# Tokens normalised by quarters and blocks, memory rounded straight from its tokens, loads reordered, and the second layer's raw pairs loaded as places get free

### What is the reference?

```python
def rmsnorm(x, g):
    y = x * lax.rsqrt(jnp.mean(x * x, axis=-1, keepdims=True) + EPS)
    return y * g

def project_mem(mem, g, w):                       # mem (1, 256, 1024)
    mk, mv = split_cols(rmsnorm(mem, g) @ w, (MEM_W, MEM_W))
    ...

for i in range(DEPTH):                            # two layers
    hp = rmsnorm(xp, pre_norm[i])                 # xp (1, 512, 1024)
    mk_p, mv_p = project_mem(mem_prompt, mem_norm[i], w_mem_kv[i])
    # layer 0: stick-breaking attention, 12 heads; layer 1: sliding window, 24 heads
    q_p, k_p, v_p, qm_p, z_p = split_cols(hp @ w_in[i], widths)
    ...
    xp = xp + rmsnorm(gate_out(o_p, om_p, z_p, w_out[i]), post_norm[i])
```

### Which lines change?

Memory tokens: ScalarE multiplies them by the gain and rounds them in one step, VectorE computes the rest from the tokens and the gain; the buffer `mem_gained` is gone. Input tokens: they are loaded in quarters with weight tiles in between; each quarter is squared by ScalarE, summed by VectorE in plain additions, and multiplied by its gain (quarters 0 and 1 by ScalarE, 2 and 3 by VectorE); the scaling by the root, the rounding and the rest then go by blocks of 128 tokens, and the values wait for their block alone. On prompt cores VectorE takes over from GpSimd the split of tile 7. Second layer: three places more on prompt cores (17 for 14), two on core 7 (12 for 10), for raw pairs, listed with the order in which they are filled; those in `u` are requested with the third last tile of the first layer, those in the ring as soon as the second layer's memory keys and values have used it.

```diff
--- before.py
+++ after.py
...
-            self.once = 0
-            self.raw_ring = 10
+            self.raw_order = [("h", 0), ("h", 1), ("h", 2), ("h", 3), ("u", 0), ("u", 1), ("in", 2), ("hi", 2), ("in", 0), ("hi", 0),
+                              ("in", 1), ("hi", 1)]
...
-            self.once = 2
+            self.early_raw = [T_HEAD + 14, T_HEAD + 18, T_HEAD + 22] + [T_OUT0 + 2 * EARLY_OUT + 2 * i for i in range(1, 5)]
+            self.raw_order = [("first", 0), ("first", 1), ("top", 0), ("h", 0), ("h", 1), ("h", 2), ("h", 3), ("u", 0), ("u", 1),
+                              ("u", 2), ("in", 2), ("hi", 2), ("in", 0), ("hi", 0), ("in", 1), ("hi", 1), ("v", 0)]
             self.mem_again = T_OUT0 + 2 * EARLY_OUT
-            self.raw_ring = 12
             self.when = {"s": [2, 3, 5, 7], "t": [4, 5, 7, 8], "v": [5, 6, 8, 9]}
...
-        self.vector_lo = [w for w in range(1, RING_TILES, 2) if w >= T_OUT0 + LEAD or w < (T_HEAD if past else RING)]
+        self.tok_lo_before = (0, 2 + self.vblocks)
+        self.vector_lo = [w for w in range(1, RING_TILES, 2) if w >= T_OUT0 + LEAD or w < (T_HEAD if past else T_V)]
         self.sb_cols = max(c + q1 - q0 for c, q0, q1 in self.blocks)
...
 
-    mem_gained = place("mem_gained", [KT, MEM], v_at + KT * MEM * 4)
...
-    raw_at = [first1 + i * UNIT for i in range(2)] if sh.once else []
-    raw_at += [h_at + i * UNIT for i in range(4)] + [ring_at + i * UNIT for i in range(3)] + [w_hi_at + i * UNIT for i in range(3)]
-    if sh.once:
+    raw_at = {("h", i): h_at + i * UNIT for i in range(4)}
+    raw_at |= {("in", i): ring_at + i * UNIT for i in range(3)} | {("hi", i): w_hi_at + i * UNIT for i in range(3)}
+    raw_at |= {("u", i): u_at + i * UNIT for i in range(2 if sh.past else 3)}
+    assert u_at + (2 if sh.past else 3) * UNIT <= work
+    if not sh.past:
         assert work + 4 * (2 * NK + 7 * NQ + 3 * SB) <= first1
-        raw_at += [u_at + 4 * (UT * NO + 2 * 2 * 512), v_at + 4 * sh.streams * SWT * KEYS]
-        assert raw_at[-1] + UNIT <= u_at and raw_at[-2] + UNIT <= top[0]
-    w1 = [place(f"w1_{i}", [RING1_UNIT, KT, P], at) for i, at in enumerate(raw_at)]
+        raw_at |= {("first", i): first1 + i * UNIT for i in range(2)}
+        raw_at |= {("top", 0): end0, ("v", 0): v_at + 4 * sh.streams * SWT * KEYS}
+        assert raw_at["v", 0] + UNIT <= u_at
+    w1 = [place(f"w1_{i}", [RING1_UNIT, KT, P], raw_at[name]) for i, name in enumerate(sh.raw_order)]
+
+
+    again = [i for i, (name, _) in enumerate(sh.raw_order) if name in ("h", "in", "hi", "v")]
+    once = len(w1) - len(again)
 
     def slot1(p):
 
-        turn, i = divmod(p - sh.once, sh.raw_ring)
-        return (p, 0) if p < sh.once else (sh.once + i, turn)
+        if p < len(w1):
+            return p, 0
+        turn, i = divmod(p - len(w1), len(again))
+        return again[i], turn + 1
+
+    def before_in_slot(p):
+
+        return again[p - len(w1)] if p < len(w1) + len(again) else p - len(again)
...
 
-        def load_mem():
-            for half in range(2):
-                ks = slice(half * KT // 2, (half + 1) * KT // 2)
-                sp.dma_start(mt[:, ks, :], a["mem"][:, ks, :]).then_inc(S(f"mem_in{half}"), 16)
+        def load_mem_half(half):
+            ks = slice(half * KT // 2, (half + 1) * KT // 2)
+            sp.dma_start(mt[:, ks, :], a["mem"][:, ks, :]).then_inc(S(f"mem_in{half}"), 16)
+
+        def load_x(q):
+            ks = slice(q * KT // 4, (q + 1) * KT // 4)
+            sp.dma_start(x_tok[:, ks, :], a["x"][:, ks, 0:NK]).then_inc(S(f"x_in{q}"), 16)
 
         sp.dma_start(gains[:, :, :, :], a["gains"].rearrange("p (c l k) -> p c l k", c=3, l=2)).then_inc(S("gains_in"), 16)
-        load_mem()
+        load_mem_half(0)
         load_tile(0)
+        load_mem_half(1)
         load_tile(1)
+        load_x(0)
+        load_tile(2)
         for dst, src in ((consts[:, :], a["consts"]), (sink[:, :], a["sink"]), (bt[0:NBUCKET, :], a["buckets"]), (rb[0:NBUCKET, :], a["rel_bias"])):
             sp.dma_start(dst, src).then_inc(S("consts_in"), 16)
-        sp.dma_start(x_tok[:, :, :], a["x"][:, :, 0:NK]).then_inc(S("x_in"), 16)
-        for w in range(2, LEAD):
-            load_tile(w)
+        load_x(1)
+        load_tile(3)
+        load_tile(4)
+        load_x(2)
+        load_tile(5)
+        load_x(3)
 
         def load_past_mem(l):
...
-        for w in range(LEAD, RING_TILES):
-            if w == T_V:
+        for w in range(RING, RING_TILES):
+            if w == T_V + RING:
                 sp.dma_start(mask_in[:, :], a["sb_mask"]).then_inc(S("masks_in"), 16)
                 sp.dma_start(key_mask[:, :], a["key_mask"]).then_inc(S("masks_in"), 16)
...
                 load_raw(sh.early_raw.index(w))
-        for n in range(len(sh.early_raw), PAIRS):
-            if n >= sh.raw_ring + sh.once:
-
-                pair_used(sp, n - sh.raw_ring)
-            elif n == len(sh.early_raw):
-
-                projected(sp, ("mv", 1, MT - 1, 1))
+            if w == RING_TILES - 3:
+
+                for n in range(len(sh.early_raw), len(w1)):
+                    if sh.raw_order[n][0] == "u":
+                        load_raw(n)
+        for n in range(sh.raw_order.index(("in", 2)), PAIRS):
+            if n >= len(w1):
+
+                pair_used(sp, before_in_slot(n))
+            else:
+                freed = {("in", 2): ("mk", 1, MH - 1), ("in", 0): ("mv", 1, MT - 1, 0), ("in", 1): ("mv", 1, MT - 1, 1)}
+                if sh.raw_order[n] in freed:
+                    projected(sp, freed[sh.raw_order[n]])
             load_raw(n)
...
         for n, _ in enumerate(mem_project(0)):
-            if n == 0:
+            if n == 1:
 
                 pe.wait_ge(S("consts_in"), 16 * 4)
                 mm(ps[0:SWH, O_BANK, 0:REL], rb[0:NBUCKET, 0:SWH], bt[0:NBUCKET, :], True).then_inc(S("bias_ready"), 1)
                 pe.wait_ge(S("sq_summed"), 1)
-                mm(ps[:, NORM_BANK, 0:MEM], ones, rs[:, 0:MEM], True)
+                mm(ps[:, NORM_BANK, 0:MEM], ones, rs_mem[:, 0:MEM], True)
                 for t in range(MT):
-                    i = mm(ps[:, NORM_BANK, MEM + t:MEM + t + 1], rs[:, t * P:(t + 1) * P], ones[:, 0:1], False)
+                    i = mm(ps[:, NORM_BANK, MEM + t:MEM + t + 1], rs_mem[:, t * P:(t + 1) * P], ones[:, 0:1], False)
                 i.then_inc(S("sum_done"), 1)
-            if n == 2:
+            if n == 5:
                 pe.wait_ge(S("ln_done"), 1)
                 norm_sum(1, NK)
-        pe.wait_ge(S("tok_lo"), 4)
 
         def head_values(g):
             s = weight_pair(t_value(g))
             for t in range(sh.vblocks):
+                if g == 0:
+
+                    pe.wait_ge(S("tok_lo"), 2 + t + 1)
                 values(("v", g, t), (h[:, :, 0, :], h[:, :, 1, :]), slice(t * P, (t + 1) * P), P, s)
 
...
-        round_tokens(0, mh_hi, mem_gained)
+            dst = ln if dst is None else dst
+            A(dst[:, 0:cols], ln[:, 0:cols], ACT.Exp, scale=-0.5).then_inc(S("rstd_done"), 1)
+
+        def round_mem(l, half):
+
+            act.wait_ge(S(f"mem_in{half}"), 16 * (l + 1))
+            for k in range(half * KT // 2, (half + 1) * KT // 2):
+                i = A(mh_hi[:, k, :], mt[:, k, :], ACT.Copy, scale=gains[:, 2, l, k:k + 1])
+            i.then_inc(S("tok_hi"), 1)
+
+        def square_x(q):
+
+            ks = slice(q * KT // 4, (q + 1) * KT // 4)
+            act.wait_ge(S(f"x_in{q}"), 16)
+            squares(x_sq[:, ks, :], x_tok[:, ks, :])
+
+        def gain_x(q):
+            act.wait_ge(S("sq_done"), 1 + q + 1)
+            for k in range(q * KT // 4, (q + 1) * KT // 4):
+                i = A(x_tok[:, k, :], x_tok[:, k, :], ACT.Copy, scale=gains[:, 0, 0, k:k + 1])
+            i.then_inc(S("x_gained"), 1)
+
+        act.wait_ge(S("consts_r"), 1)
+        A(eps[:, :], eps[:, :], ACT.Copy).then_inc(S("consts_r"), 1)
+        act.wait_ge(S("gains_in"), 16)
+        round_mem(0, 0)
         split_hi(0)
-        for half in range(2):
-            act.wait_ge(S(f"mem_in{half}"), 16)
-        squares(0, mem_sq[:, :, :], mt[:, :, :])
+        round_mem(0, 1)
+        squares(mem_sq[:, :, :], mt[:, :, :])
         split_hi(1)
-
-        act.wait_ge(S("x_in"), 16)
-        squares(1, x_sq[:, 0:KT // 2, :], x_tok[:, 0:KT // 2, :])
-        act.wait_ge(S("consts_r"), 1)
+        square_x(0)
+        gain_x(0)
+        split_hi(2)
+        act.wait_ge(S("consts_r"), 2)
         rstd(0, MEM + MT, rs_mem)
-        for w in range(2, RING):
-            split_hi(w)
-        rstd(1, NK)
-        split_hi(RING)
-        split_hi(RING + 1)
-        round_tokens(1, h[:, :, 0, :], x_tok)
+        square_x(1)
+        gain_x(1)
+        split_hi(3)
+        split_hi(4)
+        square_x(2)
+        split_hi(5)
+        square_x(3)
+        split_hi(6)
+
+        rstd(1, NK, rs, ps[:, NORM_BANK, :])
+        split_hi(7)
+        for t in range(sh.vblocks):
+
+            act.wait_ge(S("tok_scaled"), t + 1)
```

(185 more changed lines are left out.)

8 lines of the change are left out of this document (4 added, 4 removed).

### Where does the old version spend its time?

The page is one execution under the profiler, slowest core; times in us unless marked ns, Lnnn a source line. Parts: engine busy times, 40 slices in busy tenths (PEclk is TensorE's granted clock), DMA queues, the critical chain, the costliest instruction groups (busy, mean ns, idle before and its releaser), DMA issues.

```text
span 514.5 us, 8477 instructions; the slowest of 8 cores (497.8 to 514.5 us)
## 1 busy us (share of the span) xinstructions
PE 445.4 (87%) x3054; PEld 404.8 (79%) x3054; DVE 278.8 (54%) x467; ACT 177.7 (35%) x272; POOL 189.0 (37%) x79
## 2 busy tenths in 40 slices
PE   0773999996999799999999999989939999799960
PEld 0673999996799699999999999989939897466640
DVE  2796211149631756677776666674667913534312
ACT  2556022123310644544445554433363100223300
POOL 0159735447700755444445555553343000000000
PEclk9987899999799899999999999998978999989995
DMA  6983222269213653363533344468973069999931
GB/s 163 319 268 118 81 88 83 83 203 246 84 38 96 168 157 106 105 206 110 184 111 103 120 127 125 126 143 294 313 272 124 2 189 311 308 307 336 332 131 26
DMA packets 29536, 86.27 MB, mean 168 GB/s; under 512 B 5304, under 2 KB 9968, under 8 KB 29360
## 3 DMA queue, kind: packets, MB, share of 16 engines
q1 hardware_dynamic: 29488, 85.66, 53.9%
HBM read 82.18 MB, written 4.64 MB: 169 GB/s over the span
## 4 chain that ended last, share of the span: by engine, by line
PE 62%; DMA 15%; DVE 11%; SPq 5%; issue 4%; ACT 1%; POOL 0%; DVEq 0%; ACTq 0%; POOLq 0%
PE ps L653 61%; DMA prompt_w<-weights 9%; DMA prompt_w_in<-weights 3%; SPq L534 3%; DMA prompt_x_tok<-x 3%; DVE prompt_rstd L1251 2%; DVE prompt_u L1417 1%; DVE prompt_mem_silu L1374 1%; DVE prompt_sig L1372 1%; DVE prompt_mem_p L1373 1%; DVE prompt_mem_p L1372 1%; SPq L503 1%; PE ps L656 1%; DVE prompt_sig L1373 1%; DVE prompt_yT L1255 0%
## 5 line engine op out<-in xcount | busy, mean ns | idle before, releaser
L635 POOL TENSOR_TENSOR prompt_w_lo<-prompt_w_in,prompt_w_hi 128x1024 fp32r<-128x1024 f32 x75 | 188.8, 2541 | 210.2 <-ACT prompt_w_hi L1065 128.1
L653 PE MATMUL ps<-prompt_h,prompt_w_hi 128*128 128x384 f32 (+1 forms) x448 | 137.1, 379 | 4.2 <-DVE prompt_mem_q L1354 2.6
L1065 ACT ACTIVATE prompt_w_hi<-prompt_w_in 128x1024 fp32r<-128x1024 f32 x88 | 91.0, 1051 | 84.3 <-DMA prompt_w_in<-weights 84.1
L653 PE MATMUL ps<-prompt_h,prompt_w_lo 128*128 128x192 f32 (+1 forms) x352 | 102.5, 291 | 0.0
L653 PEld LDWEIGHTS ps<-prompt_h,prompt_w_hi 128*128 128x128 f32 x448 | 84.8, 192 | 12.3 <-issue 4.6
L653 PEld LDWEIGHTS ps<-prompt_h,prompt_w_lo 128*128 128x128 f32 x352 | 67.5, 192 | 4.5
L653 PE MATMUL ps<-prompt_w_hi,prompt_h 128*128 128x256 f32 x384 | 69.5, 283 | 0.0
L653 PEld LDWEIGHTS ps<-prompt_w_hi,prompt_h 128*128 128x128 f32 x384 | 60.0, 192 | 0.4 <-issue 0.4
L653 PE MATMUL ps<-prompt_w_lo,prompt_h 128*128 128x256 f32 x192 | 54.3, 283 | 0.0
L653 PE MATMUL ps<-prompt_u,prompt_w_hi 128*128 128x384 f32 x128 | 40.6, 385 | 11.2 <-DVE prompt_w_lo L1284 6.9
L653 PE MATMUL ps<-prompt_w,prompt_h 128*64 128x256 f32 (+4 forms) x320 | 37.4, 370 | 4.6 <-DMA prompt_w<-weights 4.5
(11 more groups left out here) (171 smaller groups left out, 696.0 us busy)
## 6 DMA issues: line engine op xcount, KB each, us to landing
prompt_w_in<-weights SPq DMA_DIRECT2D x88, 512.0 KB, 4.7
prompt_w<-weights SPq DMA_DIRECT2D x26, 1024.0 KB, 18.8
prompt_mem_tok<-mem SPq DMA_DIRECT2D x4, 512.0 KB, 6.6
prompt_x_tok<-x SPq DMA_DIRECT2D x1, 2048.0 KB, 14.6
bias_full<-bias_rows SPq DMA_DIRECT2D x1, 1152.0 KB
prompt_bias<-bias_full SPq DMA_DIRECT2D x2, 576.0 KB, 13.9
out_mk<-prompt_mem_kT SPq DMA_DIRECT2D x2, 512.0 KB, 13.3
out_mv<-prompt_mem_v SPq DMA_DIRECT2D x2, 512.0 KB, 15.0
```

Source lines behind the costliest of these rows:

```text
L635: G.tensor_tensor(w_lo[:, s, :, :], w_in[:, s, :, :], w_hi[:, s, :, :].bitcast(F32), ALU.subtract).then_inc(S("w_lo_done"), 1)
L653: return nc.tensor.matmul(out, lhs, rhs, start=start, stop=True, skip_group_check=True)
L1065: A(w_hi[:, w % RING, :, :], w_in[:, w % RING, :, :], ACT.Copy).then_inc(S("w_hi_done"), 1)
```

### How long did it take before?

| | us |
|---|---|
| time, median of 3 runs (lowest to highest) | 512.98 (511.51 to 515.23) |
| time of the profiled execution | 516.17 |
| span of its slowest core, core 3 | 514.5 |
| spans of cores 0 to 7 | 510.6, 504.2, 507.2, 514.5, 511.3, 506.7, 497.8, 509.3 |
| busy on core 3: TensorE / VectorE / GpSimd / ScalarE | 445.4 / 278.8 / 189.0 / 177.7 |

### What happened to the run time?

Slower: a run takes 2.2% more time than it did.

The changed kernel took 524.78 us (median of 4 runs, 524.41 to 526.17) against 512.54 us before: the ratio is 1.0225, 95% interval 1.0195 to 1.0255. It is slower, and every core's span in the profiled execution is longer (514.8 to 524.4 us, after 497.8 to 514.5 us).

What follows compares the result with a forecast made beforehand. Three waits bound it: token start, late raw weights, core 7's raw pair. Prompt cores fall from 514.5 to about 494 us; core 7, about 498, sets the end; device offset gives 500, collisions add 1: 501 us, range 492 to 510.

Steps and rivals of the forecast that it cites:

- The reduction leaves the chain: Start of a prompt core: the 7.46 us reduction over all squares is replaced by short additions as quarters land.
- The first values at 39 us, 12 us sooner: Start of a prompt core: memory projection fed earlier and scaling by blocks bring first values at 39 us, gaining 12 us.
- the last quarter's landing at 24 us: Start of a prompt core: the last token quarter, behind six weight tiles, lands at about 24 us, little later than before.
- About 8 us won by early raw pairs on a prompt core: Late second layer, raw-weight waits of 22.08 and 21.95 us: requesting 1 MB pairs earlier is worth about 8 us.
- collisions of the earlier loads: Allowance on the whole kernel's time for earlier loads colliding: 1 us added to 500 us.
- Core 7 gains 3 us at the start and 8 us by its raw pair, and sets the end at 498 us: Eighth core, with the sample: start gains about 3 us, the 16.70 us raw wait some 8; 509.3 falls to about 498.
- The other side: lists in order hold up the splits, 517 us: ScalarE and VectorE, waiting for quarters, delay weight splits; early raw loads only move the wait: 517 us; no chance of its own.

### Why was the prediction wrong?

The main cause of the slowdown is the order of the steps in the engines' lists at the start. With the change complete the kernel took 524.78 us; with the split of weight tile 5 moved ahead of the third quarter's sum and gain on VectorE, and the rounding of tiles 7 and 9 moved forward on ScalarE, and nothing else altered, it took 512.74 us (0.9958 of before, 0.9927 to 0.9989). With the new start alone, and the raw pairs loaded as before, the prompt cores took 517.3 us on the mean, where the kernel before had 506.4 us (the kernel took 526.9 us, 1.0225 of before, which core 7 set at 525.1 us). VectorE and ScalarE take their lists in order, so a weight split that TensorE needs now stood behind a step of the token norm, and the norm in turn waited for TensorE. The Trainium skill says the same of these lists (PSUM — Partial Sum Buffer, Engine vs sequencer instructions): the queues of ScalarE, VectorE and GpSimd are strict FIFO. The trace agrees: tile 5 was rounded by 31.87 us and split from 37.64 us on, while VectorE ran the quarter's sum and gain.

Point by point:

- *The reduction leaves the chain.* Right: the 7.46 us reduction over the squares is gone. But the sums of the squares did not come sooner: on core 4 they were complete at 40.26 us, after 32.5 us before.
- *The first values at 39 us, 12 us sooner.* This is the step that failed. It put the last quarter's landing at 24 us and reached the first values 15 us later, with no time for engines that wait in their lists for one another. Measured, the quarter landed at 29.5 us on the slowest core, the first product of tokens began at 65.24 us, and the values were copied out 9.3 us later than before on the mean of the prompt cores. TensorE idled 7 us for tile 5 (3.4 us of them because VectorE's sum and gain ran longer beside a split on GpSimd), ran at a granted clock of 0.52 for the next five, took the sum of the squares at 48 us although VectorE had it ready by 40.26 us, and waited again for tiles 7 and 9. With only tile 5's split moved, the kernel took 519.14 us; with all three, 512.74 us. The gain was also counted from a wrong point: the products that start at 51.38 us before are the memory's last values, and the first product of tokens came at 58.93 us on that core. As the trace reads, TensorE had waited 8.51 us there for GpSimd's splits of tiles 6 and 7, so the reduction was not all that held up the tokens. Even with the three entries moved, the first values are 3.2 us earlier than before, not 12.
- *About 8 us won by early raw pairs on a prompt core.* The mechanism was right and the size wrong: 5.9 us were won from the second layer's values to the end, but 6.2 us were lost ahead of it, because three 1 MB pairs were issued in front of the first layer's last two weight tiles. Those tiles landed 12.4 and 14.0 us after their issue, where the last three had taken 3.1 to 4.0 us. With the three pairs issued behind the last tile the kernel took 519.93 us, and that stretch was back from 34.6 to 28.2 us. The prediction saw an idle stretch of the transfers and did not ask what else was to be loaded at its edge; for collisions of the earlier loads it had added 1 us.
- *Core 7 gains 3 us at the start and 8 us by its raw pair, and sets the end at 498 us.* Its first product came 2.2 us sooner and its raw wait went (without the early pairs it took 525.1 us, with them 519.6 us, 5.5 us of the 8). But it has the same lists and the same order, and its first values came at 64.7 us, not at 54.1 us. With the whole change the slowest core was a prompt core. Core 7 did set the end, at other times than forecast, in two of the kernels tried: with the start alone (525.1 us, the prompt cores 517.3), and with the splits moved and the late pairs together (509.8 us, the prompt cores 503.3, the kernel 512.28 us).
- *The other side: lists in order hold up the splits, 517 us.* This is what happened, for ScalarE and VectorE as named. Its price was too low by 8 us; at 517 us it would still have been within 1% of the time before, and what happened, slower by over 1%, had been given a chance of 0.05. As the trace reads, the price was higher because TensorE's idle times feed the norm, which feeds the next splits.

### What carries over to other kernels?

When a step is moved into a list that an engine takes in order, ask for every later entry of the list who waits for it: a split that the busiest engine needs goes ahead of a step whose result is needed later. A chain through two or three engines that wait for one another in turn costs the sum of their waits, and no single removed instruction shows it. Fill an idle stretch of the transfers behind the last load that somebody waits for, not in front of it; and once the seven equal cores are repaired, look at the eighth.

### What did the runs show of the hardware?

Some of VectorE's operations became several times longer while GpSimd's split ran. The addition of 128x512 numbers took 0.69 us elsewhere and 2.15 us at 31.03 us on core 4, when GpSimd's split ran from 30.12 to 32.63 us; it ended 0.55 us behind that split. Two multiplications by the gain took 2.84 us under the next GpSimd split (33.91 to 36.25 us), and 0.88 us without one. A copy of memory keys out of PSUM took 0.42 us at 30.27 us, under the same split, as it did without one. The Trainium skill (SBUF — State Buffer, SBUF: two separate sides) describes an exclusive lock on a port pair that the two engines share: it holds between a GpSimd operation and a VectorE operation in a two-port mode, or one with two inputs in SBUF if the GpSimd operation reads SBUF, and the one that starts later fully blocks. The trace agrees for the addition, which has two such inputs, and for the copy, which has one in PSUM. Here it lengthened the very steps that held up tile 5, by 3.4 us in sum. The kernel before shows the reverse on core 3: GpSimd's split that started at 36.85 us, 0.34 us behind the first of VectorE's operations on the tokens, took 11.98 us, and it ended 2.2 us behind the last of them (46.61 us); elsewhere on that core such a split took 2.4 us.

After 7 us in which TensorE was busy for 0.28 us, its clock was granted at 0.52 in the next 5 us, mostly its lower level of 1.2 GHz, and then at 1.00 (2.4 GHz). Products of the same size followed one another at 0.21 us in the first of these stretches and at 0.12 us in the second.
